# Dilated attention: the next tile's exponentials ahead of this tile's probability copy on ScalarE

**Profile.** One profiled execution on the slowest core, in us unless ns is written; L12 is line 12 of the kernel. 1 busy time (PEld: TensorE's weight loads), 2 busy tenths in 40 slices (PEclk: granted clock), 3 DMA queues, 4 the chain that ended last, 5 costly groups with the idle time before them and its releaser, 6 DMA issues.

```text
span 3264.6 us, 39261 instructions
## 1 busy us (share of the span) xinstructions
PE 3100.0 (95%) x16399; PEld 2584.5 (79%) x16399; DVE 1528.1 (47%) x2139; ACT 1075.4 (33%) x2309; POOL 363.7 (11%) x433
## 2 busy tenths in 40 slices
PE   7999999999999999999989999999999999997998
PEld 4788888877778878887867888888888876777887
DVE  4456556566653223131255344444444657532453
ACT  3443443444443213232420231111222233212453
POOL 0122222232231000000010000000000111001111
PEclk9999999999999999999999999999999989997999
DMA  2211121011111111111353321111111310111001
GB/s 108 66 49 49 40 56 44 32 40 33 33 40 59 46 55 49 44 42 49 117 204 108 121 75 58 52 39 52 52 41 50 120 71 26 65 39 45 28 27 39
DMA packets 59314, 192.78 MB, mean 59 GB/s; under 512 B 7649, under 2 KB 15329, under 8 KB 49922
## 3 DMA queue, kind: packets, MB, share of 16 engines
q1 hardware_dynamic: 58272, 189.19, 16.7%
q10 hardware_dynamic: 866, 1.09, 0.1%
HBM read 156.28 MB, written 33.98 MB: 58 GB/s over the span
## 4 chain that ended last, share of the span: by engine, by line
PE 82%; DVE 10%; ACT 4%; issue 2%; DMA 2%; POOL 0%; SPq 0%; ACTq 0%; DVEq 0%; POOLq 0%
PE ps L2356 20%; PE ps L2358 19%; PE ps L2357 19%; PE ps L2233 3%; PE ps L702 3%; PE ps L708 3%; PE ps L1692 2%; PE ps L3193 1%; DVE ar L1109 1%; PE ps L1657 1%; PE ps L745 1%; PE ps L754 1%; PE ps L753 1%; PE ps L739 1%; PE ps L3252 1%
## 5 line engine op out<-in xcount | busy, mean ns | idle before, releaser
L2356 PE MATMUL ps<-r,r 128*128 128x512 f32 (+4 forms) x2848 | 1136.1, 399 | 42.2 <-DVE r L230 12.2
L2358 PE MATMUL ps<-r,r 128*128 128x512 f32 (+4 forms) x2848 | 1073.4, 377 | 0.0
L2357 PE MATMUL ps<-r,r 128*128 128x512 f32 (+4 forms) x2848 | 1071.6, 376 | 0.0
L2356 PEld LDWEIGHTS ps<-r,r 128*128 128x128 f32 (+2 forms) x2848 | 544.6, 191 | 139.6 <-issue 23.5
L2358 PEld LDWEIGHTS ps<-r,r 128*128 128x128 f32 (+2 forms) x2848 | 541.9, 190 | 102.0
L2357 PEld LDWEIGHTS ps<-r,r 128*128 128x128 f32 (+2 forms) x2848 | 545.3, 191 | 82.5 <-issue 5.1
L2356 PE MATMUL ps<-r 128*128 128x512 f32 x512 | 199.7, 390 | 0.8 <-DVE r L2349 0.8
L2358 PE MATMUL ps<-r 128*128 128x512 f32 x512 | 199.3, 389 | 0.0
L2357 PE MATMUL ps<-r 128*128 128x512 f32 x512 | 199.2, 389 | 0.0
L2606 DVE TENSOR_TENSOR ar<-ar,ps 128x512 f32<-128x512 f32 x224 | 151.3, 686 | 92.5 <-PE ps L2358 92.2
L2344 ACT ACTIVATE r<-ar 128x2048 fp32r<-128x2048 f32 x48 | 91.7, 1910 | 260.8 <-PE ps L2358 254.4
(11 more groups left out here) (322 smaller groups left out, 4153.1 us busy)
## 6 DMA issues: line engine op xcount, KB each, us to landing
ar<-wst SPq DMA_DIRECT2D x72, 1024.0 KB, 4.8
ar<-wst SPq DMA_DIRECT2D x56, 512.0 KB, 3.9
ar<-x SPq DMA_DIRECT2D x16, 512.0 KB, 10.3
ar<-sc_g SPq DMA_DIRECT2D x32, 256.0 KB, 4.9
sc_h<-ar SPq DMA_DIRECT2D x32, 256.0 KB, 2.2
sc_x<-ar SPq DMA_DIRECT2D x16, 512.0 KB, 3.1
ar<-sc_x SPq DMA_DIRECT2D x16, 512.0 KB, 3.9
sc_b<-ar SPq DMA_DIRECT2D x24, 260.0 KB, 2.0
```

What stands on the lines that cost most here:

```text
L2356: t.do.matmul(o, l[0], r[0], start=first, stop=False)
L2357: t.do.matmul(o, l[0], r[1], start=False, stop=False)
L2358: return t.do.matmul(o, l[1], r[0], start=False, stop=last)
```

**Starting point.**

| | before |
|---|---|
| median of 3 runs (lowest to highest) | 3265.81 us (3263.81 to 3266.38) |
| profiled execution: time, span | 3266.38 us, 3264.6 us |
| mean granted TensorE clock, share of full speed | 0.975 |
| busy share of the span: TensorE, VectorE, ScalarE, GpSimd | 95%, 47%, 33%, 11% |
| 1200 to 1310 us (attention of group 0): TensorE, VectorE, ScalarE busy | 103.07, 38.51, 38.01 us |
| 1400 to 1510 us (group 1): the same | 107.27, 28.99, 35.52 us |
| 1575 to 1650 us (group 2 and what follows): the same | 69.95, 24.18, 38.08 us |

**Task.**

```python
def _dilated_group(q, k, v, bias, dil, half):
    ...
    logits = (jnp.einsum('brnqhc,brnkhc->brnhqk', qr, kw) * (hd ** -0.5)
              + bias.astype(jnp.float32))
    logits = jnp.where(mask[:, None], logits, NEG)
    lse = jax.nn.logsumexp(logits, axis=-1)
    p = jnp.exp(logits - lse[..., None])
    o = jnp.einsum('brnhqk,brnkhc->brnqhc', p, vw).reshape(b, dil, lp, h, hd)[:, :, :L]
    ...
```

**Modification.** In ScalarE's program of the attention, the exponentials of tile i+1 move two steps ahead, in front of the copy of tile i's transposed probabilities, and that copy comes one step later. The number of steps is the same, and the other engines' programs are untouched.

```diff
@@ -1767,6 +1767,9 @@
             logits(0)
             yield
             for i in range(len(todo)):
+                if i + 1 < len(todo):
+                    logits(i + 1)
+                yield
                 yield
                 parts = todo[i][4]
                 n = TN[g, i]
@@ -1781,9 +1784,6 @@
                     ov = PT[x_].rearrange("p (h j n) -> p h j n", h=4, j=2)[0:m, :, 0, :]
                     iv_ = ps[0:m, 2048:3072].rearrange("p (h j n) -> p h j n", h=4, j=2)[:, :, 0, :]
                     a.do.activation(ov, iv_, ACT.Copy).then_inc(*att_pa.tick((g, i)))
-                yield
-                if i + 1 < len(todo):
-                    logits(i + 1)
                 yield
                 a.wait_ge(att_mm, (g, i, "u"))
                 if n >= 2:
```

**Estimate beforehand.** TensorE was taken to bound the dilated attention; stalls of 4.4 + 2.2 us, late loads of 2 us and 4 us in groups 0 and 1 made about 13 us, giving 3279 us, range 3270 to 3288.

**Effect.** New time over old: 1.0118, so slower.

The change makes the kernel slower: 3303.83 us (median of 4 runs, 3300.29 to 3307.48) against 3264.81 us for the kernel before on the same chip; the ratio is 1.0118, with a 95% interval of 1.0105 to 1.0132. That is 39 us, three times the 13 us that were forecast.

What follows compares the result with a forecast made beforehand.

Steps and rivals of the forecast that it cites:

- TensorE bounds the dilated attention, and a probability copy behind the next tile's exponentials makes it wait: Group 2: copy comes after next tile's exponentials, so TensorE stalls 0.74 us in six tiles (4.4 us), 2.2 us in a seventh.
- The reading that TensorE waited for the value path alone: Dilated attention before: TensorE's only waits are for value-path evictions and copies, 7.7 and 2.6 us at most per line pair.
- The late load of the stationary operand: Products with V: copied probabilities are stationary, so their load can't run ahead; estimated 0.3 us per seven stalls, 2 us.
- in groups 0 and 1 most tiles have filler matmuls that hide the swap: Groups 0 and 1: fillers hide the copy's later place in most tiles; two stalls of about 2 us remain, 4 us estimated.
- the way to not slower: Early exponentials clear ScalarE for value-path evictions, 10.3 us of waits shrink, reordering hides products' wait: about 3262 us; faster 0.05.
- Nothing behind the dilated attention took the loss up: After the attention: TensorE sets the last tile's store and the loads behind it, so all about 13 us reaches the end.

**Why the prediction was right in direction and wrong in size.**

**TensorE bounds the dilated attention, and a probability copy behind the next tile's exponentials makes it wait: right.** The forecast was six stalls of 0.74 us and one of 2.2 us in group 2, and two of about 2 us in groups 0 and 1: 10.6 us of waits for the probability copy. The trace after has six of 0.64 to 0.67, one of 2.16, and two of 2.50 and 1.69 us: 10.3 us in all. With the exponentials left in their old step and only the copy put behind them, these waits stayed (10.1 us), and the kernel took 3279.96 us, 20 us over its kernel before (a ratio of 1.0047 to 1.0077 by the interval). This half of the loss was foreseen, though the forecast left out the slow clock below. The reading that TensorE waited for the value path alone left out 2.2 us of waits for evictions of q and k; they were 2.2 us after the change too.

**The late load of the stationary operand, estimated at 0.3 us for each of seven stalls, 2 us in all: right.** The stationary operand is what TensorE loads ahead of its matmuls, here the copied probabilities. In group 2 of the kernel with only the copy put behind, the V product (the product of the probabilities with V) took 1.16 or 1.17 us on the chain of waits behind each of the seven stalls, against 0.89 before: 1.9 us together. Its weight loads waited for the copy, nine times in the changed kernel and never before. The forecast took its 0.3 us from no row, so that the size came out is in part luck. In the changed kernel the V product took the same behind six of the stalls, and 1.61 us behind the seventh, where the clock was low.

**The step that failed: "in groups 0 and 1 most tiles have filler matmuls that hide the swap", priced at 4 us for both groups.** The two groups took 28.5 us more. The fillers, matmuls of the projections put between the attention's steps, do hide the copy in all but two tiles. But the fillers on TensorE have evictions on ScalarE (copies of their results out of PSUM), and moving the exponentials ahead put them in front of those. The forecast looked only at which copy now stood behind the exponentials, not at the rest of ScalarE's program there. It named an effect on evictions only with the opposite sign, as the way to not slower: early exponentials would clear ScalarE for them.

**The main cause of what was missed** is that ScalarE works strictly in program order, and the exponentials were moved to a place where their input doesn't exist yet. They wait for VectorE's sum and maximum of a product that TensorE has only just made. ScalarE waited for VectorE ahead of its exponentials for 109.5 us in the dilated attention after the change, and for 21.1 us before. Evictions of value columns stood behind the exponentials, and TensorE's waits for these rose from 2.6 to 16.8 us, with a longest of 5.75 us. The evidence is the kernel in which the exponentials keep their place among the evictions, and only the copy is put behind them: there these waits are 2.6 us again, and groups 0 and 1 lose 4.9 and 3.6 us instead of 20.7 and 7.8. In the reverse case, with the exponentials ahead and the copy in its old step, the kernel took 3304.00 us, 44 us over its kernel before, and had nearly the waits of the whole change. Moving the copy alone by one step, still ahead of the exponentials, gave 3262.95 against 3259.97 us, a ratio of 1.0005 (0.9995 to 1.0016).

The Trainium skill, "Perfetto Trace Analysis", section "Tensor Engine Instruction (MATMUL, LD_WEIGHTS)", says that ACT, DVE and GPSIMD are strict FIFO, while TensorE's queue can pull weight loads ahead of matmuls. The trace agrees: at 1307.95 us an eviction whose matmuls had ended by about 1300.2 us started right behind the last exponential, which had waited 3.59 us for VectorE, and not before it.

**The clock was left out.** Of the 38.1 us that the three groups took longer, 26.3 are idle time of TensorE and 11.8 are longer busy time of the same matmuls. In group 2 the two parts of the latter come apart: the busy time rose by 3.5 us in the changed kernel, where the granted clock fell from 1.00 to 0.98, and by 1.9 us with only the copy put behind, where the clock stayed at 1.00. So there 1.9 us fit the late loads, and 1.6 us go with the clock. In groups 0 and 1 the busy time rose by 8.3 us; the clock fell from 0.98 to 0.94 in group 0 and was 0.96 in group 1 before and after. After the 2.50 us stall of group 0's first tile the view by windows of the kernel after shows this (us; TensorE, weight loads, VectorE, ScalarE and GpSimd busy; granted clock; DMA share; GB/s):

```profile
1216.00:1222.00 6.00, 6.00 (x19) 4.39 (x20) 0.00 (x0) 0.60 (x1) 0.00 (x0) 0.55 0.01 3
```

The clock was at its lower level, 1.2 GHz, for most of these 6 us, and that tile's V product took 5.26 us on the chain of waits against 3.52 before. But in the kernel before, the clock was low for part of the same product too, with no stall right ahead of it:

```profile
1213.00:1220.00 7.00, 6.93 (x26) 5.20 (x26) 0.16 (x1) 1.96 (x7) 0.00 (x0) 0.76 0.11 40
```

So the stall is not shown to be the cause of the whole drop, and how much of the 8.3 us the clock costs was not separated.

**Nothing behind the dilated attention took the loss up: right.** The last tile's store, the loads behind it and TensorE's next long wait all moved along: that long wait was 9.8 us before and 9.3 us after.

**What to carry to other kernels.**

An instruction in an in-order queue should stand where its input has arrived. Moving it ahead of that point moves its wait in front of everything behind it, and other work whose data is ready waits too. Before you price such a move, list what the engine executes between the new place and the old one, for all the work that is interleaved there, and look up who on the bounding engine waits for each; the engine's own idle time says little. Here ScalarE waited 94.4 us for VectorE with the exponentials in their old step and the copy put behind them, almost as much as the 109.5 us of the change, and the kernel lost half as much (20 against 39 us).

**What the runs showed that was not expected.**

The same stall did not always end in the slow clock. Behind the stall of 2.16 us in group 2, a wait for the probability copy, the changed kernel's V product took 1.61 us, and the granted clock was 0.63 in the 4.6 us from there (columns: us; TensorE, weight loads, VectorE, ScalarE and GpSimd busy; granted clock; DMA share; GB/s):

```profile
1632.40:1637.00 4.60, 4.51 (x17) 3.84 (x18) 0.00 (x0) 1.12 (x3) 0.00 (x0) 0.63 0.30 114
```

With only the copy moved behind the exponentials the same stall was 2.15 us, and there the clock of the whole of group 2 stayed at 1.00 and the group took 74.1 us instead of 75.7:

```profile
1585.10:1659.20 74.10, 64.06 (x353) 53.41 (x353) 18.27 (x28) 32.06 (x93) 0.00 (x0) 1.00 0.35 131
```

So a stall of about 2 us cost some 1.6 us more than itself in one kernel's profiled execution and nothing more in the other's. What decides it, these runs don't show.
